# First feed-forward step on the residual not yet normed; embedding product moved behind the loop; second norm by quarters

**Trace summary.** One profiled execution on the slowest core, in us unless ns is written; L12 is line 12 of the kernel. 1 busy time (PEld: TensorE's weight loads), 2 busy tenths in 40 slices (PEclk: granted clock), 3 DMA queues, 4 the chain that ended last, 5 costly groups with the idle time before them and its releaser, 6 DMA issues.

```text
span 259.5 us, 5419 instructions; the slowest of 8 cores (258.2 to 259.5 us)
## 1 busy us (share of the span) xinstructions
PE 251.1 (97%) x1890; PEld 234.8 (90%) x1890; DVE 166.7 (64%) x351; ACT 102.9 (40%) x202; POOL 3.8 (1%) x15
## 2 busy tenths in 40 slices
PE   7799999999999999999999999999999999999894
PEld 7689999789999999999699999999999999997783
DVE  0089684888784462464576676778778668878613
ACT  0223120799312120412764445645644463561231
POOL 2000020000000000000000000000000000000000
PEclk9999999999999999999999999999999999999999
DMA  5999999991059609999999899999999999700002
GB/s 132 291 357 330 338 367 252 350 323 62 3 172 270 208 0 270 311 322 340 332 348 274 266 280 327 304 336 346 340 333 352 331 341 331 249 4 0 0 3 81
DMA packets 12074, 64.07 MB, mean 247 GB/s; under 512 B 1552, under 2 KB 3344, under 8 KB 4880
## 3 DMA queue, kind: packets, MB, share of 16 engines
q1 hardware_dynamic: 10512, 61.62, 73.5%
q10 hardware_dynamic: 1536, 2.10, 2.6%
HBM read 62.80 MB, written 0.52 MB: 244 GB/s over the span
## 4 chain that ended last, share of the span: by engine, by line
PE 93%; DMA 3%; DVE 2%; ACTq 1%; issue 0%; ACT 0%; DVEq 0%
PE bank L687 31%; PE bank L358 7%; PE bank L602 6%; PE bank L364 5%; PE bank L351 5%; PE bank L353 4%; PE bank L352 4%; PE bank L696 4%; PE bank L708 4%; PE bank L697 4%; DMA slot<-xw 3%; PE bank L391 2%; PE bank L754 2%; PE bank L759 1%; PE bank L755 1%; PE bank L589 1%
## 5 line engine op out<-in xcount | busy, mean ns | idle before, releaser
L687 PEld LDWEIGHTS bank<-hT,slot 128*128 128x128 f32 x704 | 82.1, 190 | 2.6 <-issue 0.6
L687 PE MATMUL bank<-hT,slot 128*128 128x130 f32 x704 | 82.7, 275 | 0.0
L1262 DVE SCALAR_TENSOR_TENSOR conv_ab<-bank,conv,conv_ab 128x128 f32<-128x128 f32 x88 | 30.8, 350 | 21.4 <-ACT conv_ab L918 16.5
L963 DVE TENSOR_TENSOR down_lo<-slot,down_hi 128x1024 fp32r<-128x1024 f32 x22 | 26.7, 1216 | 0.0
L918 ACT ACTIVATE conv_ab<-bank,conv 128x128 f32<-128x128 f32 x44 | 19.9, 452 | 15.3 <-PE bank L687 15.3
L768 ACT ACTIVATE down_hi<-slot 128x1024 fp32r<-128x1024 f32 x22 | 23.1, 1048 | 4.4 <-DMA slot<-w_units 4.4
L768 ACT ACTIVATE part<-slot 128x512 fp32r<-128x512 f32 (+1 forms) x20 | 17.4, 874 | 8.1 <-DMA slot<-lead 8.1
L963 DVE TENSOR_TENSOR part<-slot,part 128x512 fp32r<-128x512 f32 (+1 forms) x20 | 20.1, 1006 | 0.0
L696 PE MATMUL bank<-down_hi,g_hi 128*128 128x512 f32 x44 | 19.2, 436 | 0.5 <-DVE g_hi L1278 0.5
L930 ACT ACTIVATE conv_ab<-conv_ab 128x128 f32<-128x128 f32 x22 | 6.8, 310 | 31.3 <-DVE conv_ab L1262 31.3
L358 PEld LDWEIGHTS bank<-slot,slot 128*128 128x128 f32 x160 | 18.4, 191 | 0.2
(11 more groups left out here) (217 smaller groups left out, 387.0 us busy)
## 6 DMA issues: line engine op xcount, KB each, us to landing
slot<-w_units SPq DMA_DIRECT2D x49, 1024.0 KB, 12.0
slot<-x_units SPq DMA_DIRECT2D x6, 1024.0 KB, 30.9
slot<-lead SPq DMA_DIRECT2D x4, 256.0 KB, 10.2
gains<-ln SPq DMA_DIRECT2D x1, 1024.0 KB, 11.0
slot<-xw ACTq DMA_DIRECT2D x3, 256.0 KB, 9.3
slot<-lead ACTq DMA_DIRECT2D x2, 256.0 KB, 9.7
slot<-lead SPq DMA_DIRECT2D x3, 128.0 KB, 4.0
cst_b<-cst_b_in SPq DMA_DIRECT2D x1, 324.0 KB, 22.7
```

The costliest lines, as they stand in the source:

```text
L687: last = mm(dst, w[:, part, k, :], hT[:, k, :], start=k == 0, stop=k == NK - 1)
L963: return V.tensor_tensor(dst, src, hi.bitcast(fp32), ALU.subtract)
L1262: last = V.scalar_tensor_tensor(out=c, in0=u, scalar=par[:, 2 - back:3 - back], in1=c, op0=ALU.mult, op1=ALU.add)
```

**Old kernel.**

| what | value |
|---|---|
| median of 3 runs | 262.54 us (261.66 to 283.78) |
| profiled execution, its own time | 261.24 us |
| profiled execution, span of the slowest core | 259.5 us |
| spans of the 8 cores | 258.2 to 259.5 us |
| TensorE busy (PE) | 251.1 us, 97% |
| VectorE busy (DVE) | 166.7 us, 64% |
| ScalarE busy (ACT) | 102.9 us, 40% |
| chain that ended last, share of TensorE | 93% |
| HBM read | 62.80 MB, 244 GB/s over the span |

**Reference program.**

```python
def layer_norm(x, g, b):
    mu = x.mean(-1, keepdims=True)
    var = jnp.square(x - mu).mean(-1, keepdims=True)
    return (x - mu) * lax.rsqrt(var + LN_EPS) * g + b

def conv_ffn(x, w_up, conv_w, conv_b, w_down):          # D_FF = 2816
    u = x @ w_up                                        # 1024 -> 2 * 2816
    u = causal_depthwise_conv(u, conv_w, width=3) + conv_b
    a, b = jnp.split(u, 2, axis=-1)
    return (jax.nn.gelu(a) * b) @ w_down

h = layer_norm(ALPHA * x + mix, ln1_g, ln1_b)
h = layer_norm(ALPHA * h + conv_ffn(h, w_up, conv_w, conv_b, w_down), ln2_g, ln2_b)
h = h + jax.nn.sigmoid(h @ w_ple_gate) * (p @ w_ple_proj)   # p: 256 wide
```

**Change tried.** The first step of the loop (`f == 0`) multiplies `hg`, which is `res` times the gain of the norm, with the norm's bias as column 131; its result is then multiplied by the root and gets the product of the bias column added, in `u0`. From the second step on the products read `hT` as before; `hT` is made in groups of two, three and three tiles, the last group's bias on VectorE. ScalarE runs one gelu on a spare column ahead of the loop. The embedding's weight is loaded at the end of the queue, into space of `res`, and its product is cut into eight parts, one ahead of the last down product, the others in the second norm. That norm now makes `h2` first, in quarters, and transposes the quarters; the products with `gains` and the diagonal are gone. The first gate piece takes its rows in another order, with two transpositions between them.

```diff
 UNITS += _ffn
-SHARED = [u for u in UNITS if u not in PREVIOUS + OTHERS + LEAD]
+SHARED = [u for u in UNITS if u not in PREVIOUS + OTHERS + LEAD] + ["ple"]
...
+        hg = over("hg", k_pre, [NK, QW + 1])
...
+            sp.wait_ge(l_var, 1)
+            sp.wait_ge(l_h, Z_LAST.start)
+            sp.wait_ge(l_h_last, 1)
+            sp.dma_start(ple_w[:, :], w_units[SHARED.index("ple")]).then_inc(ple_s, 16)
...
-            wait_unit(pe, "ple")
-            pe.wait_ge(pT_s, 16)
-            pe.wait_ge(l_x, 1)
-            ple_w = unit("ple", (2, MODEL))
-            for half in range(2):
-                for k in range(2):
-                    last = mm(bank(4 + half), pT[:, k, :], ple_w[:, k, half * W:(half + 1) * W], start=k == 0,
-                              stop=k == 1)
-            last.then_inc(ple_done, 1)
-
-
-
             def up(f, part):
                 if part == 0:
                     wait_unit(pe, f"up{f}")
                 w = unit(f"up{f}", (2, NK, P))
-                if f >= 2:
+                if f == 2:
+                    pe.wait_ge(u0_s, part + 1)
+                if f > 2:
                     pe.wait_ge((c_a, c_done)[part], f - 1)
-                dst = bank(U_BANK[f % 2][part])[:, 0:QW]
+                rows, x = (QW + 1, hg) if f == 0 else (QW, hT)
+                dst = bank(U_BANK[f % 2][part])[:, 0:rows]
                 for k in range(NK):
                     if f == 0 and part == 0:
 
-                        pe.wait_ge(l_h, k + 1)
+                        pe.wait_ge(l_hg, k // 3 + 1)
+                    elif f == 1 and part == 0:
+                        if k < Z_LAST.start:
+                            pe.wait_ge(l_h, k + 1)
+                        else:
+                            pe.wait_ge(l_h_last, 1)
                         pe.wait_ge(l_halo, 1)
-                    last = mm(dst, w[:, part, k, :], hT[:, k, :], start=k == 0, stop=k == NK - 1)
+                    last = mm(dst, w[:, part, k, :], x[:, k, :], start=k == 0, stop=k == NK - 1)
                 last.then_inc(u_done, 1)
 
             def down(f):
@@ -723,40 +730,72 @@
                 if 2 <= f < NF - 1:
                     down(f - 2)
                 up(f, 1)
-            for f in range(NF - 3, NF):
-                down(f)
+            ple_rows = ple_w[:, :].rearrange("p (k m) -> p k m", k=2)
+
+            def embed(parts):
+                for q, k in parts:
+                    dst = bank(4 + q // 2)[:, q % 2 * QUARTER:(q % 2 + 1) * QUARTER]
+                    last = mm(dst, pT[:, k, :], ple_rows[:, k, q * QUARTER:(q + 1) * QUARTER], start=k == 0, stop=k == 1)
+                return last
+
+            EMBED = [(q, k) for q in range(4) for k in range(2)]
+            down(NF - 3)
+            down(NF - 2)
+            pe.wait_ge(ple_s, 16)
+            pe.wait_ge(pT_s, 16)
+            embed(EMBED[:1])
+            down(NF - 1)
 
 
 
             pe.wait_ge(c_done, NF)
-            pe.wait_ge(gains_s, 16)
-            tiles = [(half, k, slice(half * W + k * P, half * W + (k + 1) * P)) for half in range(2) for k in range(4)]
-            for half, k, cols in tiles:
-                mm(bank(T_BANK[half])[:, k * P:(k + 1) * P], gains[:, 1, cols], ident, start=k == 0, stop=False,
-                   skip_group_check=True)
-            pe.wait_ge(n_diag, 1)
-            for half, k, cols in tiles:
-                if k == 0:
-                    pe.wait_ge(n_cg, half + 1)
-                last = mm(bank(T_BANK[half])[:, k * P:(k + 1) * P], centred[:, cols], diag[:, :], start=False,
-                          stop=k == 3, skip_group_check=True)
-                if k == 3:
-                    last.then_inc(n_T, 1)
-
-            for n, piece in enumerate(PIECES):
-                dst = bank(GATE_BANK[n])[:, 0:piece.stop - piece.start]
-                cols = [slice((k % 2) * MODEL + piece.start, (k % 2) * MODEL + piece.stop) for k in range(NK)]
+            embed(EMBED[1:7])
+
+            def turn(q):
+                pe.wait_ge(n_h, q + 1)
+                for i in range(2):
+                    last = transpose(bank(T_BANK[q])[:, i * P:(i + 1) * P],
+                                     h2[:, q * QUARTER + i * P:q * QUARTER + (i + 1) * P])
+                last.then_inc(n_T, 1)
+
+            def gate_columns(k, piece):
+                return slice((k % 2) * MODEL + piece.start, (k % 2) * MODEL + piece.stop)
+
+            def gate_high_rows(n, k):
+                dst = bank(GATE_BANK[n])[:, 0:PIECES[n].stop - PIECES[n].start]
+                cols = gate_columns(k, PIECES[n])
+                if n == 0 and k % 2 == 0:
+                    pe.wait_ge(n_hi, k // 2 + 1)
+                mm(dst, h2T_hi[:, k, :], gate_hi[k // 2][:, cols], start=k == 0, stop=False)
+                mm(dst, h2T_hi[:, k, :], parts[SLOT[f"gate{k // 2}"]][:, cols], start=False, stop=False)
+
+            def gate_low_rows(n, k):
+                dst = bank(GATE_BANK[n])[:, 0:PIECES[n].stop - PIECES[n].start]
+                if n == 0 and k % 4 == 0:
+                    pe.wait_ge(n_lo, k // 4 + 1)
+                return mm(dst, h2T_lo[:, k, :], gate_hi[k // 2][:, gate_columns(k, PIECES[n])], start=False,
+                          stop=k == NK - 1)
+
+            turn(0)
+            turn(1)
+            embed(EMBED[7:]).then_inc(ple_done, 1)
+            pe.wait_ge(gate_lo_s, GATE_TASKS)
+            for k in range(4):
+                gate_high_rows(0, k)
+            turn(2)
+            turn(3)
+            for k in range(4):
+                gate_low_rows(0, k)
+            for k in range(4, NK):
+                gate_high_rows(0, k)
+            for k in range(4, NK):
+                last = gate_low_rows(0, k)
+            last.then_inc(gt_done, 1)
+            for n in range(1, len(PIECES)):
                 for k in range(NK):
-                    if n == 0 and k == 0:
-                        pe.wait_ge(gate_lo_s, GATE_TASKS)
-                    if n == 0 and k % 4 == 0:
-                        pe.wait_ge(n_hi, k // 4 + 1)
-                    mm(dst, h2T_hi[:, k, :], gate_hi[k // 2][:, cols[k]], start=k == 0, stop=False)
-                    mm(dst, h2T_hi[:, k, :], parts[SLOT[f"gate{k // 2}"]][:, cols[k]], start=False, stop=False)
+                    gate_high_rows(n, k)
                 for k in range(NK):
-                    if n == 0 and k % 4 == 0:
-                        pe.wait_ge(n_lo, k // 4 + 1)
-                    last = mm(dst, h2T_lo[:, k, :], gate_hi[k // 2][:, cols[k]], start=False, stop=k == NK - 1)
+                    last = gate_low_rows(n, k)
                 last.then_inc(gt_done, 1)
...
-                act.wait_ge(l_z, m + 1)
+            A(spare[:, :], ones_rms[:, 0:1], ACT.Gelu_apprx_tanh)
+            for m in range(Z_LAST.start):
+                act.wait_ge(l_z, 1 if m < Z_TILES[0].stop else 2)
                 A(hT[:, m, HALO:QW], res[:, m, HALO:QW], ACT.Identity, bias=ln1_b[:, m:m + 1]).then_inc(l_h, 1)
 
 
...
+                if f == 0:
+                    act.wait_ge(u0_s, part + 1)
...
+            own(V.tensor_copy(hg[:, :, QW:QW + 1], ln1_b.unsqueeze(2)))
+
+            def with_gain(n):
+
+                tiles = GROUPS[n]
+                shape = [P, tiles.stop - tiles.start, QW]
+                dve.wait_ge(r_added, n + 1)
+                V.tensor_tensor(hg[:, tiles, 0:QW], res[:, tiles, :], ln1_g[:, tiles].unsqueeze(2).to_broadcast(shape),
+                                ALU.mult).then_inc(l_hg, 1)
+
+            own(V.tensor_scalar(bias_h[:, :], ln1_b, halo_keep, None, ALU.mult))
+            settle()
             for n, tiles in enumerate(GROUPS):
                 count = tiles.stop - tiles.start
                 dve.wait_ge(o_done, n + 1)
                 V.tensor_tensor(res[:, tiles, :], res[:, tiles, :],
                                 bank(OUT_BANK[n])[:, 0:count * QW].rearrange("p (m t) -> p m t", m=count), ALU.add)\
                     .then_inc(r_added, 1)
+                if n == 0:
+                    with_gain(0)
+            with_gain(1)
+            with_gain(2)
 
 
             def by_tile(x):
                 return x.unsqueeze(2).to_broadcast([P, NK, HALO])
 
-            own(V.tensor_scalar(bias_h[:, :], ln1_b, halo_keep, None, ALU.mult))
-            dve.wait_ge(r_added, 3)
-            own(V.tensor_tensor(halo[:, :, :], res[:, :, 0:HALO], by_tile(ln1_g), ALU.mult))
-
             dve.wait_ge(l_rstd, 1)
             refine(rstd1[:, :], bank(2)[:, 0:QW], LN_EPS, newton[:, :])
-            for m in range(NK):
-
-                V.scalar_tensor_tensor(out=res[:, m, :], in0=res[:, m, :], scalar=ln1_g[:, m:m + 1], in1=rstd1[:, :],
-                                       op0=ALU.mult, op1=ALU.mult).then_inc(l_z, 1)
-                if m == 0:
-                    own(V.scalar_tensor_tensor(out=halo[:, :, :], in0=halo[:, :, :], scalar=halo_keep,
+            dve.wait_ge(l_hg, 3)
+            for n, tiles in enumerate(Z_TILES):
```

(100 more changed lines are left out.)

**Predicted.** TensorE, busy for 97% of the span, was taken to bound the kernel where the change acts. 3.1 us at the front plus 0.4 us at the back gave 3.5 us off 262.5 us: 259.0 us, range 257.2 to 261.3 us.

**After the run.** The kernel now needs 1.1% less time.

The changed kernel takes 258.35 us (median of 6 runs, 258.16 to 259.70) against 262.10 us of the kernel before (median of 6 runs, 261.66 to 283.78). The ratio is 0.9888, with an interval of 0.9866 to 0.9909: 2.4 to 3.5 us less, so faster, but by less than 2%. The two medians alone are 3.75 us apart, a little outside that interval; the text goes by the interval. The profiled execution took 258.16 us, with spans of 254.6 to 256.5 us on its cores; before it was 261.24 us.

The account below looks back on a forecast made before the run.

Parts of the forecast that it names:

- The front: Before the first up product: embedding moved away, first step's sixteen products start in its place; 3.4 us less about 0.3 us, 3.1 us.
- The first term: At the front: gain of 3.4 us, as the first step starts where the embedding product started, at 123.09 us.
- the 4.2 us allowed: At the front: the first step's 32 records last at most 4.2 us, to about 127 us, when normed tiles are just ready.
- The second term: At the first down product, which waits for its input: about 0.3 us lost to VectorE's later start on the first taps.
- The back: After the last down product: embedding products fill the gap, first gate product comes earlier, inline transpositions cost 0.6 us; net 0.4 us.
- forecast 1.0: At the second norm: first gate product at about 243.2 us instead of 244.22 us.
- 0.6 us for the transpositions: In the gate products: transpositions of the last two quarters stand inline and cost 0.6 us.
- No loss on TensorE in the loop: Feed-forward loop: an earlier TensorE stretches ScalarE's 4.4 us of weight waits, but no loss on TensorE is expected.
- two steps of slack: In the loop: two filter steps lie between a split of the down weights and its use, so no TensorE loss.
- The strongest counter-case: In the loop: the weight stream cannot follow and binds it; with the inline transpositions the time stays at 262.6 us.

**Why the prediction was right, and where a step missed.**

The prediction was 259.0 us (257.2 to 261.3), from 3.1 us at the front and 0.4 us at the back; the kernel takes 258.35 us, a ratio of 0.9888 (2.4 to 3.5 us less). The stages that carry it are the forecast ones. That the sum comes so close is in part luck: the median core gained 3.64 us and the slowest one lost some of it again, as told below.

**Main cause, shown: one gap of TensorE at the first norm, filled with the first feed-forward step.** The time from the start of the variance product to the first up product fell from 5.34 to 2.30 us on the median core. The embedding product had only covered the wait for the normed tiles; it now covers another wait behind the loop. Front and loop together, up to the start of the second norm's statistics, went from 117.62 to 114.68 us: 2.94 of the 3.64 us that the median core gains from the variance product to the end. Both halves are needed. With the embedding product put back alone the kernel took 1.0034 times the time of the kernel before, and front and loop 117.32 us: 2.64 of the 2.94 us are gone. With the first step on normed tiles alone it took 1.0056 times, with TensorE idle for 3.52 us in the gap. In both a fallen clock adds to the time, so these two ratios are not the price of the gap alone; but on the one core whose clock stayed full in the run with the embedding product put back the stages still added up to 137.56 us, against 138.27 us before and 134.63 us with the change.

**The front, forecast 3.1 us, measured 2.94 us.** I took 3.4 us less 0.3 us for the taps that start later. The first term measured 3.04 us: the first step was to start where the embedding product had started, but the variance product ends at 123.62 us instead of 123.25 us, since the new products with the gain stand between the additions that feed it. The first step's 32 records took 3.77 us, within the 4.2 us allowed, and the second step followed without a wait, as forecast. The second term measured 0.10 us: the first down product came 2.63 us earlier, with a wait of 0.52 us for its gated input `g_hi`, but on most cores only 0.10 us of the delay was left at the end of the loop. The two errors, 0.36 us too much and 0.20 us too little, partly cancel.

**The back, forecast 0.4 us, measured 0.70 us.** The first gate product follows the statistics' start after 4.53 us instead of 5.41 us (0.88 us, forecast 1.0). From the first gate product to the end it now takes 15.42 us instead of 15.24 us, 0.18 us more, where I had put 0.6 us for the transpositions. They are not that cheap: the first gate piece, which holds them, grew from 5.67 to 6.12 us on every core, 0.45 us. The second and third piece, with the same products as before and the clock at full, became 0.10 and 0.12 us shorter. No step of the prediction had that, no run explains it, and it is most of why the back came out better than forecast: luck.

**"No loss on TensorE in the loop": this step failed.** ScalarE did wait longer for weights (6.0 us instead of 4.4 us), as forecast, but two steps of slack did not absorb it on every core. On two of eight cores the loop took 0.55 and 0.71 us more than the 112.38 us of the others, one of them the slowest core. There the last split but one (ScalarE's rounding of the down weights, which waits for them) began 102.24 us after the first up product, and the statistics 10.85 us later. The kernel before had one such core, 0.58 us above its own 112.28 us, and it was not the slowest. In a run with only half of the gate weights loaded, that split at 103.99 us put them at 114.82 us, 10.83 us later. It is part of why the profiled spans differ by 3.0 us and not by 3.64 us. What makes the weights late is open. Loading 2 MB less of gate weights did not cure it (ratio 0.983, 0.979 to 0.987, with waits as long), nor did issuing the embedding's weight only after the last down weights had landed (ratio 0.9884). The changed kernel was not run again next to either, so a small effect of theirs could be hidden by a difference between chips.

**What I had not priced: TensorE's clock.** The embedding parts behind the loop do more than use idle time. Without them TensorE idled 2.90 us there, and on seven of eight cores the granted clock fell from 1.00 to 0.50 (from 2.4 to 1.2 GHz), for some 6 to 7 us on the slowest; the stretch from the first gate product to the end took 17.15 us instead of 15.42 us on the median core. On the eighth core, with the same idle stretch, the clock stayed at 1.00 and that stretch took 15.54 us. The kernel before had products with the gains in that place, so the change kept something that it could have lost. The Trainium skill, TensorE: Matmul & The Clock Gate, section "What's actually happening", describes the throttled clock as the default state that activity releases. The trace agrees in this: the clock fell after TensorE had stood idle and came back to 1.00 while it worked.

**The strongest counter-case** was a weight stream that binds the loop and leaves the time at 262.6 us. Its mechanism is real, but it took 0.7 us of the slowest core and not 3.5 us. Its 262.6 us does not follow from the prediction's own terms either: with the 0.4 us of the back kept it is 262.1 us.

**One forecast of a run missed without being settled.** With both parts put back at the front, and the embedding computed a second time behind the loop, I expected 0.997 and measured 1.0040 (1.0014 to 1.0066), though its back was 0.64 us shorter than that of the kernel before. Its front was 0.65 us longer (5.99 against 5.34 us): 0.40 us since the variance product ends later, the other 0.25 us, as far as the traces tell, since the grouped scaling reaches the first tiles later. Most of its cores had late weights. How much of the latter was its own extra megabyte was not tried. So the back's 0.70 us is read from the traces; no run shows it as a gain in the measured time.

**What to carry to other kernels.**

Where the busiest engine waits for a norm, look for work of the next stage that is linear in the unnormed data: root and bias can be applied to its result, and whatever used to fill the gap can fill another one. Before filler is moved away, ask what the granted clock will do there: here idle stretches of 2.90 and 3.52 us were followed, on all cores but one, by a clock at half, which cost about 1.7 us behind the loop and about 1.4 us at its start. And when the bound engine is moved ahead by 3 us, compare all cores, since the stream behind it is late on some and not on others, and the slowest one is timed.

**What the runs showed that I had not expected.**

- The clock fell after idle stretches of 2.90 and 3.52 us in both places where they were made, but not on every core: one of eight kept 1.00 through the same 2.90 us. It did not fall after one of 1.07 us in the kernel before, nor after one of 2.12 us that late weights made at the end of the loop (1.00 in the windows after it). At half of it a product of 128x512 takes 0.63 us instead of 0.40 us.
- With the table of the gelu loaded ahead of the loop, the two runs with both parts at the front took at least 111.9 us from the first up product to the statistics, against 112.27 us before. No run moves the load alone, so that it is the cause is not shown. The load takes 1.28 us in every trace; the Trainium skill, ScalarE: Activation LUTs, section "What ACT_TABLE_LOAD costs", measures 1283 ns, and the trace agrees.
- Dropping 2 MB of 63 MB from a stream whose DMA engines are 99% busy did not bring the last weights forward: the last split but one still started 9.9 to 12.1 us after their issue ended, against 9.1 to 10.8 us in the changed kernel.
